# Where a feed-forward stage multiplies its adaptive weights: gate and up only, or down as well

**Profile.** The page is one execution under the profiler, slowest core; times in us unless marked ns, Lnnn a source line. Parts: engine busy times, 40 slices in busy tenths (PEclk is TensorE's granted clock), DMA queues, the critical chain, the costliest instruction groups (busy, mean ns, idle before and its releaser), DMA issues.

```text
span 2379.6 us, 31769 instructions
## 1 busy us (share of the span) xinstructions
PE 2248.4 (94%) x13257; PEld 1947.9 (82%) x13257; DVE 1435.3 (60%) x1859; ACT 771.4 (32%) x1072; POOL 440.3 (19%) x217
## 2 busy tenths in 40 slices
PE   7686999999999998989999999989999998999997
PEld 6675999998888888857888888888888888678997
DVE  6635787556555557786677774565654226765444
ACT  3323444442222212264322222132222213344443
POOL 1001454002222000134022220002222000241420
PEclk9867999999999999999999999999999999999998
DMA  5302788555543554510366654535553234204663
GB/s 184 120 13 75 218 221 222 158 159 151 149 134 100 158 151 145 141 45 3 88 200 170 175 158 130 147 109 152 141 149 99 85 106 131 89 19 135 185 169 115
DMA packets 473605, 315.22 MB, mean 132 GB/s; under 512 B 26975, under 2 KB 435430, under 8 KB 473462
## 3 DMA queue, kind: packets, MB, share of 16 engines
q1 hardware_dynamic: 433904, 237.56, 35.8%
q10 hardware_dynamic: 39558, 75.64, 10.9%
HBM read 312.10 MB, written 1.05 MB: 132 GB/s over the span
## 4 chain that ended last, share of the span: by engine, by line
PE 80%; DVE 12%; ACT 4%; issue 3%; DMA 1%; POOL 0%; SPq 0%; POOLq 0%; ACTq 0%; DVEq 0%
PE ps L1606 23%; PE ps L1608 23%; PE ps L1607 23%; DVE ada_acc L955 3%; PE ps L1744 3%; ACT w_hi L569 2%; PE ps L1599 2%; DVE w_lo L935 2%; PE ps L2033 1%; PE ps L1995 1%; DVE tmp_a L991 1%; DVE u_lo L998 1%; PE ps L1625 1%; DVE st L1455 1%; ACT u_hi L683 1%
## 5 line engine op out<-in xcount | busy, mean ns | idle before, releaser
L1606 PE MATMUL ps<-u_hi,w_hi 128*128 128x512 f32 (+2 forms) x2608 | 891.3, 342 | 40.4 <-DVE u_lo L998 17.9
L1608 PE MATMUL ps<-u_hi,w_lo 128*128 128x512 f32 (+2 forms) x2608 | 878.6, 337 | 0.0
L1607 PE MATMUL ps<-u_lo,w_hi 128*128 128x512 f32 (+2 forms) x2608 | 878.4, 337 | 0.0
L935 DVE TENSOR_TENSOR w_lo<-raw,w_hi 128x2048 fp32r<-128x2048 f32 (+1 forms) x238 | 502.9, 2113 | 250.8 <-ACT w_hi L569 249.7
L569 ACT CAST w_hi<-raw 128x2048 fp32r<-128x2048 f32 (+1 forms) x238 | 418.4, 1758 | 521.4 <-PE ps L1608 499.9
L1606 PEld LDWEIGHTS ps<-u_hi,w_hi 128*128 128x128 f32 x2608 | 499.7, 192 | 98.2 <-issue 16.5
L1608 PEld LDWEIGHTS ps<-u_hi,w_lo 128*128 128x128 f32 x2608 | 499.7, 192 | 50.4
L1607 PEld LDWEIGHTS ps<-u_lo,w_hi 128*128 128x128 f32 x2608 | 500.2, 192 | 49.1
L1540 POOL TENSOR_TENSOR hf_lo<-tmp_b,hf_hi 128x512 fp32r<-128x512 f32 (+1 forms) x88 | 237.6, 2700 | 1017.9 <-ACT hf_hi L697 1017.9
L955 DVE SCALAR_TENSOR_TENSOR ada_acc<-ada_w,sc_c,ada_acc 128x512 f32<-128x512 f32 x504 | 393.3, 841 | 3.9 <-DMA ada_w<-in_w_ada 3.9
L694 ACT ACTIVATE tmp_a<-ps 128x512 f32<-128x512 f32 (+1 forms) x120 | 60.2, 502 | 708.0 <-PE ps L1608 630.0
(11 more groups left out here) (274 smaller groups left out, 1947.9 us busy)
## 6 DMA issues: line engine op xcount, KB each, us to landing
ada_w<-in_w_ada ACTq DMA_DIRECT2D x144, 512.0 KB, 3.8
raw<-in_w_ffn_gate SPq DMA_DIRECT2D x88, 512.0 KB, 4.0
raw<-in_w_ffn_up SPq DMA_DIRECT2D x88, 512.0 KB, 5.3
raw<-in_w_in SPq DMA_DIRECT2D x52, 512.0 KB, 5.0
raw<-in_w_ffn_down SPq DMA_DIRECT2D x64, 384.0 KB, 3.6
raw<-in_w_ffn_down SPq DMA_DIRECT2D x64, 320.0 KB, 4.2
raw<-in_w_expert_gate SPq DMA_DIRECT2D x32, 512.0 KB, 4.3
raw<-in_w_expert_up SPq DMA_DIRECT2D x32, 512.0 KB, 5.6
```

The costliest lines, as they stand in the source:

```text
L935: tt(w_lo[:, slot, 0:elems], raw[:, slot, 0:elems], w_hi[:, slot, 0:elems].bitcast(F32), ALU.subtract).then_inc(lo_done.sem, 1)
L1606: mm(acc, w1, m_hi, start=(first and i == 0), stop=False)
L1607: mm(acc, w1, m_lo, start=False, stop=False)
L1608: ins = mm(acc, w2, m_hi, start=False, stop=(last and i == n - 1))
```

**Timings so far.**

| what | value |
|---|---|
| time, median of 3 runs | 2382.1 us (2380.95 to 2382.5) |
| profiled execution, time / span | 2381.37 us / 2379.6 us |
| TensorE (PE) busy | 2248.4 us, 94% of the span |
| VectorE (DVE) busy | 1435.3 us, 60% |
| ScalarE (ACT) busy | 771.4 us, 32% |
| GpSimd (POOL) busy | 440.3 us, 19% |
| chain of waits that ended last | PE 80%, DVE 12%, ACT 4%; by line: `ada_acc` L955 3%, `ada_sums` L1744 3% |
| `ada_acc` L955 (DVE) | 504 instructions, 393.3 us |
| loads of `ada_w` | 144 of 512 KB, 3.8 us from issue to landing |

**Computes.**

```python
for l in range(DEPTH_2):
    mod_x = (silu(c) @ w_ada[l] + b_ada[l])[:, None, :]      # w_ada[l]: 1024 x 9216
    mod_c = silu(c_ctx) @ w_ada[l] + b_ada[l]
    sh1, sc1, g1, shm, scm, gm, sh2, sc2, g2 = split(mod_x, 9)
    ...
    h = h + 0.5 * g1 * swiglu(modulate(rms_norm(h), sh1, sc1), w_ffn1_gate[l], w_ffn1_up[l], w_ffn1_down[l])
    ...                                                      # the same for the context rows hc, by mod_c
    # attention, modulated by shm, scm, gm
    h = h + 0.5 * g2 * swiglu(modulate(rms_norm(h), sh2, sc2), w_ffn2_gate[l], w_ffn2_up[l], w_ffn2_down[l])

def swiglu(u, w_gate, w_up, w_down):
    return (silu(u @ w_gate) * (u @ w_up)) @ w_down          # hidden size 2816
```

**Modification.** The table `ADA` loses its rows for the two down stages. The gate and up stage ahead of `f1b` takes nine chunks in place of five, at two quarters a unit in place of one; that of layer 1 (`l1_f1a`) takes the four chunks that `f2b` had and its own five, likewise at two a unit. The numbers of the chunks stay in order; the units of the down stages, and their tails (`ada_tail`, with `ada_sums` and `ada_out` in the closing unit), no longer touch `ada_w`.

```diff
-        ADA = {"moe_a": (1, 4, 2, 1), "f1a": (5, 5, 1, 1), "f1b": (10, 4, 1, 1), "f2a": (17, 10, 1, 2), "f2b": (27, 4, 1, 1),
-               "l1_f1a": (31, 5, 1, 1)}
+        ADA = {"moe_a": (1, 4, 2, 1), "f1a": (5, 9, 1, 2), "f2a": (17, 10, 1, 2), "l1_f1a": (27, 9, 1, 2)}
...
-                ffn_down(L["f1b"], None if last else "f1b", (f"l{l}b", h2, T2), keep=(14, 15))
+                ffn_down(L["f1b"], None, (f"l{l}b", h2, T2), keep=(14, 15))
...
-            def halves_norm(nm, l, m, nw, after, add_half, convert, tail=None, second=True):
+            def halves_norm(nm, l, m, nw, after, add_half, convert, second=True):
...
                         add_half(1).then_inc(acc_free.sem, 1)
-                        if tail is not None:
-                            ada_out(tail)
...
-                ffn_down(L["f1b"], add_gated(T2), None if last else "f1b", keep=2)
+                ffn_down(L["f1b"], add_gated(T2), None, keep=2)
...
-            def close_down(stg, nm, hi, lo, kt2, tail):
+            def close_down(stg, nm, hi, lo, kt2):
...
                     if q == 1:
                         ins.then_inc(unit_done.sem, 1)
-                        if tail is not None:
-                            ada_sums(tail)
...
-                ffn_down(L["f1b"], L["sig"][0], T2, 11, hf_hi, hf_lo, FFN_F, None if last else "f1b", f"l{l}b", T2, keep=2)
-                close_down(L["f1b"], f"l{l}b", hf_hi, hf_lo, 11, None if last else ada_tail("f1b", 16))
+                ffn_down(L["f1b"], L["sig"][0], T2, 11, hf_hi, hf_lo, FFN_F, None, f"l{l}b", T2, keep=2)
+                close_down(L["f1b"], f"l{l}b", hf_hi, hf_lo, 11)
```

More of the change, by code:

```diff
@@ L912, in _ @@
                 ffn_up(L["f2a"], L["sig"][1], TQ, FFN_F, hf_hi, None if last else "f2a")
-                ffn_down(L["f2b"], None if last else "f2b", ("end2", h2, SEQ) if last else ("l1a", h2, T2),
+                ffn_down(L["f2b"], None, ("end2", h2, SEQ) if last else ("l1a", h2, T2),
                          keep=() if last else (14, 15))
@@ L1394, in _ @@
                     before = layers[0]["f2b"]
-                    halves_norm("l1a", l, 0, "ffn1", before, add_half_down(before, "l1a"), next_two(before),
-                                ada_tail("f2b", 16))
+                    halves_norm("l1a", l, 0, "ffn1", before, add_half_down(before, "l1a"), next_two(before))
                 ffn_up(L["f1a"], L["sig"][0], T2, FFN_F, "l1_f1a" if last else "f1a")
                 gates(l, 0, 0.5)
-                ffn_down(L["f1b"], add_gated(T2), None if last else "f1b", keep=2)
+                ffn_down(L["f1b"], add_gated(T2), None, keep=2)
                 halves_norm(f"l{l}b", l, 3, "mix", L["f1b"], add_half_down(L["f1b"], f"l{l}b"), next_two(L["f1b"]),
-                            None if last else ada_tail("f1b", 16), second=not last)
+                            second=not last)
                 gates(l, 3, 1.0)
@@ L1510, in _ @@
                 gates(l, 6, 0.5)
-                ffn_down(L["f2b"], add_gated(TQ), None if last else "f2b", keep=0 if last else 2)
+                ffn_down(L["f2b"], add_gated(TQ), None, keep=0 if last else 2)
             norm("end2", h2, SEQ, split=False)
@@ L2078, in _ @@
                        whole=last)
-                ffn_down(L["f2b"], L["sig"][1], TQ, 11, hf_hi, hf_lo, FFN_F, None if last else "f2b",
+                ffn_down(L["f2b"], L["sig"][1], TQ, 11, hf_hi, hf_lo, FFN_F, None,
                          "end2" if last else "l1a", TQ, keep=0 if last else 2)
                 if not last:
-                    close_down(L["f2b"], "l1a", hf_hi, hf_lo, 11, ada_tail("f2b", 16))
+                    close_down(L["f2b"], "l1a", hf_hi, hf_lo, 11)
             norm("end2", SEQ, KD - 1)
```

**Forecast.** TensorE was taken to set the time in gate and up stages, with waits on VectorE at two quarters a unit. Per pair of stages 12.3 - 5.1 - 4.7 = +2.5 us, together +5.0: 2387.1 us, range 2380 to 2392.

**After the run.** New time over old: 1.0069, so slower.

The changed kernel takes 2401.23 us (median of 4, 2399.54 to 2402.46), the kernel before 2382.3 us beside it. The ratio is 1.0069, 95% interval 1.0056 to 1.0082: slower by 18.9 us. The profiled execution has a span of 2398.8 us, against 2379.6.

What follows compares the result with a forecast made beforehand.

Steps and rivals of the forecast that it cites:

- Sums of four more chunks in a gate and up stage: First gate and up stage of each layer: four more groups of column sums, 1.68 us each, inside its +12.3 us.
- The steady wait: Gate and up stages at two quarters a unit: each chunk costs 0.62 us of waiting beside its sums.
- The down stages: Both down stages: each loses three groups of sums, 5.1 us, and a wait at its end, 4.7 us.
- the freed end: End of each down stage: last update of h to next low weights, 16.08 us against 20.78, saves 4.7 us.
- The stage made of nine equal pairs: Each changed gate and up stage: nine chunks and four plain units need 261.0 us against 248.7 before, +12.3.
- 9 x 24.14 + 43.7: Each changed gate and up stage: nine pairs of units at 24.14 us plus four plain units, 261.0 us.
- the usual pair of the second feed-forward: Layer 0's second feed-forward: two units take 24.14 us from sums to sums, against 23.52 without waiting.
- The prediction's way to the other side: Both changed stages: VectorE ends 0.6 us sooner, 11.2 us of waiting fall away, 2376 us; chances faster 0.10, same 0.42.

**Why the prediction was wrong.**

The change moves the multiplications and column sums of four chunks of the adaptive product out of each of two down stages into the gate and up stage ahead of it, at two quarters of a chunk a unit in place of one. The prediction was +5.0 us, 2387.1 us, with a range to 2392; 2401.2 was measured, +18.9. It had the direction, and the wait that makes the kernel slower. What failed is the length of the two gate and up stages: it took all their pairs of units to be alike, which leaves out what follows some of the waits.

**The main cause.** At two quarters a unit VectorE ends a chunk's multiplications after TensorE has ended the unit in front of the sums, so TensorE, which sets the time, waits at every chunk, and behind some waits it runs at half its clock for a while. With the sums put one unit later, on a second accumulator, and the same work on every engine, the time was 2379.9 us in place of 2401.2; with VectorE's instructions at half width it was 2379.6. With only the pace changed, and nothing moved out of the down stages, the kernel before went from 2383.1 to 2397.6 us. So the loss is the wait and what follows it; the move itself, freed of it, is worth about 3 us.

**Sums of four more chunks in a gate and up stage: right.** The prediction's +12.3 us for such a stage holds 4 x 1.68 = 6.7 us for them. Without the wait the stages are 7.3 and 7.4 us longer than before.

**The steady wait: right.** It had 0.62 us a chunk. A pair of units takes 24.13 us with the wait and 23.61 without: 0.52.

**The down stages: right.** It had 5.1 us for three groups of sums (3 x 1.68 is 5.04) and 4.7 us for the freed end, 9.8 for each stage. Measured were 5.3 + 4.7 and 5.3 + 4.9.

**The stage made of nine equal pairs: the step that failed.** It was put as "9 x 24.14 + 43.7", with the usual pair of the second feed-forward for all, and gave +12.3 us for each of the two stages; measured were +21.1 in layer 0 and +15.3 in layer 1. Two things are not in a usual pair.

The first is the clock. After the waits, in three places of layer 0's stage and two of layer 1's, the step between matmuls goes from 0.23 to 0.43 us for six to eight matmuls, each time 1.3 to 1.6 us; with the first sums of layer 0 (3.58 us in place of 1.95) this is 6.2 us in layer 0's stage and 3.3 in layer 1's. The trace of before has one such place, in the stage from which the usual pair was taken, layer 0's second gate and up stage (the chain there, then the granted clock, eighth column, behind the first of the two groups of sums):

```profile
1358.91 1.95 PE ps L1744 x16
...
1384.66 1.95 PE ps L1744 x16
```

```profile
1361.00:1368.00 7.00, 7.00 (x25) 5.55 (x24) 6.87 (x9) 1.32 (x2) 2.82 (x1) 0.76 0.52 162
```

From these sums to the next are 25.75 us; the other eight steps of that stage are about 24.13. The prediction has no term for it. It is a part of that pace: in the traces of the changed kernel and of four variants of it or of the kernel before, the same unchanged stage has two such places each time. Counting it in would not have been enough, though: spread over the nine steps, the 1.6 us make 1.6 us more for a stage of nine pairs, and 8.8 and 3.0 us were missing. How many waits are followed by the lower clock varies, and what decides it is not shown. With a matmul put into the wait only one of the five places was left. In the Trainium skill, the page "TensorE: Matmul & The Clock Gate", section "A second HAM failure mode: psum-queue depth-cycling", tells of a kernel whose TensorE is idle for very short times between groups of matmuls, and whose clock goes back and forth between its two levels; this case's trace agrees: 0.27 us of idle time and sixteen one-column instructions stand in front of a stretch with a mean granted clock of 0.76.

The second is the first chunk of layer 0's stage, where TensorE waited 3.2 us in place of 0.27: 2.9 us. VectorE is late there, since it has the rows of another norm to write before unit 0's product (its quarters of unit 0 run from 541.39 to 547.3), and ScalarE's queue, in which a load of a quarter waits for VectorE to free a slot, holds back the activation and the cast behind that load. ScalarE's row in the changed kernel:

```profile
544.66 3.03 ACTq L586 DMA_DIRECT2D ada_w<-in_w_ada  x2
547.79 0.60 ACT L693 ACTIVATE tmp_a<-ps 128x512 f32<-128x512 f32 x1 [7.87 <-DVE ada_acc L954]
```

The cast behind this activation starts 15.15 us after the cast before it; in the kernel before it was 12.25 us, 2.9 less. That VectorE's multiplications, and with them the sums, start late for this reason is read from the traces; it was not tried by itself. In layer 1, where no such rows stand ahead, the first wait is 0.28 us.

Put together, layer 0's stage: 7.3 for sums, 9 x 0.52 = 4.7 for waits, 2.9 for the first chunk, 6.2 for the clock, 21.1 in all against 21.1 measured and 12.3 predicted. Layer 1's: 7.4 + 4.7 + 3.3 = 15.4 against 15.3. The range was too narrow for the same reason: its upper end left 5 us for all that a usual pair does not show. Another 3.1 us of the difference between the traces lie in stretches that the change does not touch; 1.5 of them go with one more place at the lower clock in layer 0's second gate and up stage, and the rest stays open.

The prediction's way to the other side, that the sums find their operands ready and the waits fall away, was priced at 2376 us by the waits alone, 6.1 us below the kernel before. When that was made so, by putting the sums one unit later, the time was 2379.9 us, 3.2 below it: faster by 0.14% (0.04% to 0.23%).

**What to carry to other kernels.**

Work that is moved "under" a busy engine is free only if its last result is ready before the busy engine asks for it: compare the end of the helper's chain with the start of the consumer, not its busy share with the stage's length. If it is late by a little every time, let the consumer ask one step later with a second buffer: here that turned 18.9 us of loss into 3 us of gain without any work taken away. And where a stretch of the same pace exists in the trace of before, take its mean with its exceptions, and leave room in the range for more of them, since an "exception" (25.75 among 24.13) may be what the pace costs.

**What the hardware showed.**

A wait of TensorE of 0.27 us in front of sixteen one-column instructions, in a stage that is otherwise full of matmuls, was in two of eight such cases of layer 0's first gate and up stage and two of nine of layer 1's followed by about eight matmuls at half the clock, 1.6 us. Without the wait the same sixteen instructions were followed by none in eighteen cases, both with the sums put one unit later and with VectorE's instructions at half width. The wait does not always bring it: with only the pace changed, layer 1's stage has five such waits and no stretch at half the clock. In layer 0's stage the lost clock cost more than the idle time (6.2 us against 5.4, of which 3.2 in the first wait), and no busy share shows it: only the granted clock of short stretches and the step between matmuls do.
